# Decoder block on eight cores: x gathered only as far as a core's own tokens, all attention scores ahead of the gate projection, pooled channels by shifted sums

## The chip, the cores and the metric

One Trainium2 chip, all 8 cores, one launch. Each core computes 64 of the 512 tokens, and cores don't exchange anything. The metric is the device time in microseconds of the slowest core.

## The reference, cut to what matters

```
xn   = rmsnorm(x, g_pre1) * (1 + scale1) + shift1          # shift, scale, gate = silu(c) @ w_ada + b_ada
proj = xn @ w_in      # [pool channels 512 | q latent 256 | kv latent 128 | rope key 32 | gate A | gate B]
y_pool = pool(windows 2, 4, 8, 16; causal mean over the window, minus the token; per-group 128x128; scale) @ w_pool_o
y_mla  = causal latent attention (8 heads, 64 + 32 rotary, keys of all earlier tokens) @ w_mla_o
h = x + gate1 * rmsnorm((sigmoid(gate_a) * y_pool + sigmoid(gate_b) * y_mla) @ w_out, g_post1)
xn2 = rmsnorm(h, g_pre2) * (1 + scale2) + shift2
y2  = PEER: 8 heads, product keys 2 x 128, top 16 of 16384 experts; sum of gate * gelu(xn2 . u[e]) * v[e]
out = h + gate2 * rmsnorm(y2, g_post2)
```

All float32. A token's keys are the tokens up to itself; the mask makes every later one -inf.

## The kernel before, in words

**Data.** A core's tokens are 64 b to 64 b + 63, b its number. The host lays x out in an order of the core's own: first the window (16 tokens of the past and the 64 of its own), then all other tokens ascending. In the chip x is `xa`, four pieces of 128 tokens, transposed (features on partitions), [128, 4, 8, 128]. All 512 tokens are loaded and projected, also those after the core's last one; the mask, from a row of the key's places (`token`) and a column of the query's place (`place`), hides them.

**The stream.** All weights come through `ring`, eight slots of 1 MB (128 rows of 8 KB). `STREAM` (lines 57 to 66) is the fixed order of 50 blocks: "A" blocks (w_ada) and "W" blocks (w_in and the later projections), j = 0 to 7 A0 to A7; 8, 9 W0, W1 (pool channels); 10 to 13 A8 to A11; 14, 15 W2, W3; 16, 17 W4, W5; 18, 19 A12, A13; 20, 21 W6, W7; 22, 23 A14, A15; 24, 25 W8, W9; 26 to 29 A16 to A19; then the output and query projections, and last A20 to A23. SP issues them in that order (line 340), and before block j it waits until block j - 8 was used: DVE's `s_ada` for an A block, PE's `s_wused` for a W block. So the order of slots freed is A0, A1, ..., with W0 for j = 16, W1 for 17, A8 to A11 for 18 to 21, W2 and W3 for 22 and 23, W4 and W5 for 24 and 25, A12 and A13 for 26 and 27, W6 and W7 for 28 and 29. Between the blocks SP also issues x (piece 0 after A0, pieces 1 to 3 after A3, line 345), the latent weights (349), tables, `wkT` and rows (351 to 353, after A7), and the routing keys (357).

**DVE** turns each A block into a partial sum of the modulation (`ada_block`, line 595, four instructions), in the order of a handwritten list between its other work: A0 to A3, the first norm (`xw`, lines 638 to 646), A4 to A7, latents, norms and rotary keys, A8, then A9, A10, mask (720), A11, the softmax (724 to 729), copies of the transposed probabilities (732) and of the pooled channels (734), A12, copy of the attention output `oT` (737), A13, A14 and so on to A19.

**PE** in its own order: c transposed (876), x rows transposed, the squares of the window, column sums of A0 to A7, latents of all 512 tokens (`latents`, `q_latents`, `kv_bias`, line 917 and 867), `pool_half(0)`, query up projection, transposes of the keys (1007, 1011), `pool_half(1)`, absorbed queries (`wkT`), key places into bank 7, three `score_rope`, `gate_half(0,0)`, `score_latent` of three pairs and both for the fourth, `gate_half(0,1)`, transposes of the probabilities (1046), the four band matmuls, context, the grouped pool map, attention output, `gate_half(1,0)` and so on. Scores of a pair of heads fill one bank of 512 columns; a float32 matmul shows as two instructions. `pool_half` multiplies with the window as stationary operand (80 columns) and 512 weight columns moving; the band matrix, [80, 4, 64], then does window mean and subtraction.

**ACT** copies banks, takes squares of x (439), scales `xa` (449), does the exponentials (475). **POOL** clears and fills constants (365 to 374), adds squares (381, 391), spreads the shift (386), and then issues one gather of 128 experts' rows (8 KB each) for each of 64 slots, into eight buffers `raw` (406, 416); the first waits for the first routing result `eidx` (819). For each slot DVE takes the dot product (844), ACT the gelu and gate, PE the sum.

The lines the change touches, as they stand:

```
            for p in range(PAIRS):                                      # DVE
                dve.wait_ge(s_att, p + 1)
                link(v.tensor_tensor(bank[2 + p][:], bank[2 + p][:], mask[:], ALU.add))
                v.tensor_reduce(nmax[:, p:p + 1], bank[2 + p][:], AX_X, ALU.max, negate=True).then_inc(s_max, 1)
            for p in range(3):                                          # PE
                score_rope(p, True, False)
            gate_half(0, 0)
            pe.wait_ge(s_qa, 1)
```

## Time and profile before

| | us |
|---|---|
| three runs | 391.65, 390.53, 389.95; median 390.53 |
| the profiled execution | 391.65 |
| its slowest core, first to last instruction (core 2) | 389.9 |
| all cores | 384.4 to 389.9 |
| busy on core 2: PE / DVE / ACT / POOL | 247.8 / 223.8 / 105.8 / 87.3 |
| moved by DMA per core | 126.8 MB, mean 325 GB/s |

The page describes core 2. The profiled execution's own time is its longest span and 1.75 us around it. In the slices a digit is tenths of a slice of 9.7 us.

### The profile page before, as it was taken

The page shows a single profiled execution, that of the slowest core. Times are in us where ns is not written, and L with a number is a line of the kernel's source. Part 1 is how long each engine was busy: PE and PEld are TensorE (multiplying, and loading weights), DVE is VectorE, ACT ScalarE, POOL GpSimd, SP SyncE. Part 2 cuts the span into 40 slices and gives each one's busy share as a digit, 9 for nine tenths or more (in the row PEclk, how much of TensorE's full clock was granted, in tenths as well). Part 3 has the DMA queues.
Part 4 walks back from the last instruction along what each step waited for, and adds up shares of the span by engine and source line. Part 5 has one row for each costly group of instructions (what it writes and reads, how often), then busy time and mean ns, then how long its engine had stood idle before and what let it go on. Part 6 is the DMA issues. An engine that isn't in the chain of part 4 may idle for free.

```text
span 389.9 us, 3113 instructions; the slowest of 8 cores (384.4 to 389.9 us)
## 1 busy us (share of the span) xinstructions
PE 247.8 (64%) x969; PEld 96.7 (25%) x969; DVE 223.8 (57%) x470; ACT 105.8 (27%) x292; POOL 87.3 (22%) x92
## 2 busy tenths in 40 slices
PE   0729589999870974895527456456664466576874
PEld 0629585434310222453101001011000110000111
DVE  2779727918699313080499666984338734444352
ACT  1342212104300021141406232062321622223333
POOL 4024020000000000007114544226332162323400
PEclk9999877869995888699555856858555585555897
DMA  7999999999889999999999999999999999999991
GB/s 188 312 372 330 307 367 325 343 339 326 288 278 323 345 345 338 348 349 349 344 315 326 341 339 346 345 327 346 349 329 324 334 340 334 340 345 343 342 355 67
DMA packets 18134, 126.77 MB, mean 325 GB/s; under 512 B 2035, under 2 KB 2307, under 8 KB 3523
## 3 DMA queue, kind: packets, MB, share of 16 engines
q0 software_dynamic: 9648, 67.11, 50.6%
q1 hardware_dynamic: 8290, 59.30, 45.3%
q10 hardware_dynamic: 180, 0.16, 0.1%
q8 instruction: 8, 0.13, 0.1%
q14 instruction: 8, 0.07, 0.1%
HBM read 126.31 MB, written 0.26 MB: 325 GB/s over the span
## 4 chain that ended last, share of the span: by engine, by line
DMA 42%; PE 25%; DVE 22%; ACT 5%; issue 2%; POOL 2%; SPq 0%; POOLq 0%; DVEq 0%
DMA raw<-in_expert_uv,eidx 29%; PE bank L867 22%; DVE mod L595 10%; DMA ring<-in_wstream 8%; DMA raw<-in_expert_uv,last_idx 4%; DVE raw L844 3%; PE bank L917 2%; POOL raw L406 1%; ACT wd L560 1%; ACT L552 1%; ACT L538 1%; ACT wg L556 1%; DVE xw L646 1%; DVE cand L815 1%; DVE cand L812 1%
## 5 line engine op out<-in xcount | busy, mean ns | idle before, releaser
L867 PE MATMUL bank<-raw,wd 128*64 128x512 f32 x256 | 106.7, 947 | 82.6 <-ACT wd L560 79.8
L844 DVE SCALAR_TENSOR_TENSOR raw<-raw,xn2d 128x1024 f32<-128x1024 f32 x64 | 77.8, 1225 | 85.7 <-DMA raw<-in_expert_uv,eidx 83.1
L406 POOL DMA_INDIRECT raw<-in_expert_uv,eidx x61 | 67.0, 1098 | 234.2 <-DVE eidx L819 121.2
L595 DVE SCALAR_TENSOR_TENSOR mod<-ring,csm,mod 128x512 f32<-128x512 f32 x96 | 73.0, 760 | 8.8 <-DMA mod<-in_b_ada 3.8
L867 PEld LDWEIGHTS bank<-raw,wd 128*64 128x64 f32 x256 | 19.3, 189 | 167.0 <-ACT wd L560 154.2
L552 ACT ACTIVATE gel<-actv 128x1 f32<-128x1 f32 x64 | 12.9, 201 | 127.5 <-DVE raw L844 127.5
L867 PE MATMUL bank<-ring,xw 128*64 128x512 f32 (+1 forms) x80 | 26.9, 698 | 0.0
L560 ACT ACTIVATE wd<-keep,wg 128x64 f32<-128x64 f32 x64 | 22.2, 348 | 2.1
L556 ACT ACTIVATE wg<-gate,gel 128x1 f32<-128x1 f32 x64 | 18.8, 294 | 2.1
L867 PE MATMUL bank<-ring,xn2T 128*64 128x256 f32 x128 | 17.6, 436 | 0.7 <-ACT xn2T L520 0.7
L917 PE MATMUL bank<-latw,xa 128*128 128x160 f32 x64 | 12.3, 354 | 4.8 <-ACT xa L449 4.8
L917 PEld LDWEIGHTS bank<-latw,xa 128*128 128x128 f32 x64 | 11.4, 235 | 4.9 <-issue 4.9
L867 PEld LDWEIGHTS bank<-ring,xn2T 128*64 128x64 f32 x128 | 10.3, 158 | 7.5 <-issue 3.4
L867 PEld LDWEIGHTS bank<-ring,xw 128*64 128x64 f32 (+1 forms) x80 | 8.0, 165 | 16.8 <-issue 16.8
L867 PE MATMUL bank<-ones,mod 128*128 128x1 f32 x32 | 5.8, 303 | 8.4 <-DVE mod L595 8.4
L867 PE MATMUL bank<-ring,ypT 128*64 128x512 f32 x16 | 5.0, 784 | 9.6 <-DMA ring<-in_wstream 9.6
L867 PE MATMUL bank<-ring,mT 128*64 128x512 f32 x32 | 8.8, 700 | 0.9 <-ACT mT L495 0.7
L381 POOL TENSOR_TENSOR sqx<-sqx 128x512 f32<-128x512 f32 x3 | 3.9, 1289 | 20.9 <-ACT sqx L439 20.6
L761 DVE RECIPROCAL stat<-stat 128x1 f32<-128x1 f32 x3 | 0.5, 164 | 13.7 <-ACT stat L507 13.7
L775 DVE MAX8 top_v<-sc 128x8 f32<-128x128 f32 x8 | 1.9, 283 | 11.0 <-ACT sc L533 11.0
L449 ACT ACTIVATE xa<-xa,mcol 128x512 f32<-128x512 f32 x8 | 5.1, 708 | 11.6 <-DVE mcol L608 11.6
L867 PEld LDWEIGHTS bank<-ones,mod 128*128 128x128 f32 x32 | 5.5, 260 | 9.0 <-DVE mod L595 9.0
(192 smaller groups left out, 268.3 us busy)
## 6 DMA issues: line engine op xcount, KB each, us to landing
ring<-in_wstream SPq DMA_DIRECT2D x50, 1024.0 KB, 16.9
latw<-in_lat_w SPq DMA_DIRECT2D x2, 832.0 KB, 25.4
tab<-in_tab SPq DMA_DIRECT2D x1, 1571.5 KB, 36.3
xa<-in_xa SPq DMA_DIRECT2D x1, 1536.0 KB, 20.5
key_sb<-in_keys SPq DMA_DIRECT2D x1, 1024.0 KB, 19.2
raw<-in_expert_uv,eidx POOLq DMA_INDIRECT x61, 19.9
xa<-in_xa SPq DMA_DIRECT2D x1, 512.0 KB, 10.3
wkT<-in_k_upT SPq DMA_DIRECT2D x1, 256.0 KB, 34.5
```

The costliest lines, as they stand in the source:

```text
L381: nc.gpsimd.tensor_tensor(sqx[:, 0, :], sqx[:, 0, :], sqx[:, k, :], ALU.add).then_inc(s_sqs, 1)
L406: nc.gpsimd.indirect_dma_start(raw[:, n % NB].rearrange("p a d -> p (a d)"), None, expert_uv, index).then_inc(s_got[n % NB], 16)
L449: a.activation(xa[:, :, k, :], xa[:, :, k, :], ACT.Copy, scale=mcol[:, 0, k:k + 1]).then_inc(s_xs, 1)
L538: a.activation(gexp[:, 1, :], gexp[:, 0, :], ACT.Exp).then_inc(s_ge, 1)
L552: a.activation(gel[:, col], actv[:, col], ACT.Gelu_apprx_tanh).then_inc(s_gelu, 1)
L556: a.activation(wg[:, col], gate[:, p % 2, k:k + 1], ACT.Copy, scale=gel[:, col]).then_inc(s_wg, 1)
L560: a.activation(wd[:, n % NWD, :], fold[:, 0:TOK], ACT.Copy, scale=wg[:, col]).then_inc(s_wd, 1)
L595: last = v.scalar_tensor_tensor(m, ring[:, ring_slot("A", i), k, :], csm[:, 2, 4 * kh + k:4 * kh + k + 1], m, ALU.mult, ALU.add)
L646: v.tensor_scalar(xw[:, k, :], xw[:, k, :], mcol[:, 0, k:k + 1], mcol[:, 1, k:k + 1], ALU.mult, ALU.add).then_inc(s_xn, 1)
L844: v.scalar_tensor_tensor(raw[:, n % NB, 0, :], raw[:, n % NB, 0, :], 1.0, xn2d[:].rearrange("p e n -> p (e n)"), ALU.mult, ALU.mult, accum ...
L867: return nc.tensor.matmul(o, l, r, start=bool(first), stop=bool(last))
L917: return nc.tensor.matmul(o, l, r, start=bool(clears), stop=bool(last), skip_group_check=True)
```

## The change

- `x_first` (piece 0) is read as before. Pieces 1 to 3 come from `x_rest`, [384 rows, 1024], by three indirect gathers that POOL issues, row index from `x_idx`. `x_idx` comes with `cg` (its 3 more rows, transposed by PE, copied by DVE). For pieces that hold no token before the core's last one, all indices are 384, over the bound of 383, and such rows are skipped; `xa[:, 1:4]` is cleared by DVE first. Pieces kept: none for blocks of tokens 0 and 1, one for 2 and 3, two for 4 and 5, three for 6 and 7.
- Cores take token blocks in the order 0, 7, 1, 6, 2, 5, 3, 4: cores 0 and 2 keep no piece, 4 and 6 one, 5 and 7 two, 1 and 3 three. The host puts the output back in order.
- PE: `pool_half(1)` after the key places; then for each pair rope, latent and a product of the identity with the mask, all into the pair's bank; then `gate_half(0,0)`, the transposes, `gate_half(0,1)`. `kv_bias(4..7)` follows all of `q_latents(4..7)`.
- `pool_half` has the weights stationary and the window moving: 16 products of 128x128 with 80 columns in each half. Band matrix and band matmuls go. ACT copies the channels (own tokens, and the past with a factor of 0 on the first block) before the exponentials. POOL makes sums over 2, 4, 8 and 16 tokens by four shifted additions, two multiplications by 1/count and one subtraction.
- DVE: mask ahead of A9 and A10, no mask additions, A11 between the third and the fourth pair's reduction, A13 ahead of the copy `oT`, no copy of the pooled channels.

```diff
-X_AFTER = (("A", 0), ("A", 3))
+X_AFTER = ("A", 0)
...
+BLOCK_OF = (0, 7, 1, 6, 2, 5, 3, 4)
...
@@ sync
-                    sp.dma_start(xa[:, c, :, :], xa_in[:, c, :, :]).then_inc(s_x[i], 16)
+                if (kind, b) == X_AFTER:
+                    sp.dma_start(xa[:, 0, :, :], x_first).then_inc(s_x[0], 16)
@@ gpsimd
             nc.gpsimd.memset(mod[:, 2:6, :], 0.0).then_inc(s_zero_r, 1)
+            pool.wait_ge(s_xidx, 1)
+            pool.wait_ge(s_zero_x, 1)
+            for c in range(1, KCH):
+                index = bass.IndirectOffsetOnAxis(ap=x_idx[:, c - 1:c], axis=0)
+                nc.gpsimd.indirect_dma_start(xa[:, c, :, :].rearrange("p k n -> p (k n)"), None, x_rest, index,
+                                             bounds_check=(KCH - 1) * P - 1, oob_is_err=False).then_inc(s_x[1], 16)
...
+            pool.wait_ge(s_xps, 2)
+            own = slice(PAST, WIN)
+            boxes = [xpool, box, box2, box, box2]
+            for i in range(4):
+                w = 2 ** i
+                o = boxes[i + 1][:, i - 1:, 2 * w - 1:WIN] if i % 2 else boxes[i + 1][:, i:, 2 * w - 1:WIN]
+                first = i - 1 if i and i % 2 == 0 else i
+                t = boxes[i]
+                if i:
+                    pool.wait_ge(s_box, i)
+                nc.gpsimd.tensor_tensor(o, t[:, first:, 2 * w - 1:WIN], t[:, first:, w - 1:WIN - w], ALU.add
+                                        ).then_inc(s_box, 1)
+            pool.wait_ge(s_box, 4)
+            nc.gpsimd.tensor_tensor(mx[:, 0:4:2, :], box[:, 0:4:2, own], inv_n[:, 0:4:2, :], ALU.mult).then_inc(s_box, 1)
+            nc.gpsimd.tensor_tensor(mx[:, 1:4:2, :], box2[:, 0:3:2, own], inv_n[:, 1:4:2, :], ALU.mult).then_inc(s_box, 1)
+            pool.wait_ge(s_box, 6)
+            nc.gpsimd.tensor_tensor(mx[:], mx[:], xpool[:, :, own], ALU.subtract).then_inc(s_mx, 1)
@@ scalar
+            act.wait_ge(*multiplied(W_POOL + 1))
+            pooled = bank[6][:, 0:POOL_G * WIN].rearrange("p (g n) -> p g n", g=POOL_G)
+            a.activation(xpool[:, :, PAST:WIN], pooled[:, :, PAST:WIN], ACT.Copy).then_inc(s_xps, 1)
+            a.activation(xpool[:, :, 0:PAST], pooled[:, :, 0:PAST], ACT.Copy, scale=past).then_inc(s_xps, 1)
...
-            a.activation(xpool[:], bank[6][0:WIN, :], ACT.Copy).then_inc(s_xps, 1)
@@ vector
             v.memset(mod[:, 0:2, :], 0.0).then_inc(s_zero_c, 1)
+            v.memset(xa[:, 1:KCH, :, :], 0.0).then_inc(s_zero_x, 1)
             dve.wait_ge(s_ctr, 1)
+            v.tensor_copy(x_idx[:], bank[7][:, 2 * ND:CGR]).then_inc(s_xidx, 1)
...
+            dve.wait_ge(s_keypos, 1)
+            v.tensor_scalar(mask[:], bank[7][:], place, -1e30, ALU.is_gt, ALU.mult).then_inc(s_mask, 1)
             ada_block(9)
             ada_block(10)
-            dve.wait_ge(s_keypos, 1)
-            link(v.tensor_scalar(mask[:], bank[7][:], place, -1e30, ALU.is_gt, ALU.mult))
-            ada_block(11)
             for p in range(PAIRS):
+                if p == PAIRS - 1:
+                    ada_block(11)
                 dve.wait_ge(s_att, p + 1)
-                link(v.tensor_tensor(bank[2 + p][:], bank[2 + p][:], mask[:], ALU.add))
                 v.tensor_reduce(nmax[:, p:p + 1], bank[2 + p][:], AX_X, ALU.max, negate=True).then_inc(s_max, 1)
...
-            dve.wait_ge(s_band, 1)
-            v.tensor_copy(mx[:], bank[6][:, 0:POOL_G * TOK].rearrange("p (g t) -> p g t", g=POOL_G)).then_inc(s_mx, 1)
             ada_block(12)
+            ada_block(13)
             dve.wait_ge(s_op, 1)
...
-            ada_block(13)
@@ tensor
             def pool_half(kh):
                 w = weights(W_POOL + kh)
                 for j in range(4):
-                    last = matmul(bank[6][0:WIN, :], xw[:, 4 * kh + j, :], w[:, j, :], kh + j == 0, kh and j == 3)
+                    for g in range(POOL_G):
+                        last = beside(bank[6][:, g * WIN:(g + 1) * WIN], w[:, j, g * P:(g + 1) * P], xw[:, 4 * kh + j, :],
+                                      kh + j + g == 0, kh and j == 3)
                 last.then_inc(s_wused, 1)
...
-            pool_half(1)
...
+            pool_half(1)
             pe.wait_ge(s_qrot, 1)
...
-            for p in range(3):
+            pe.wait_ge(s_qa, 1)
+            for p in range(PAIRS):
                 score_rope(p, True, False)
+                score_latent(p, False, False)
+                if p == 0:
+                    pe.wait_ge(s_mask, 1)
+                matmul(bank[2 + p][:], ident, mask[:], False, True).then_inc(s_att, 1)
             gate_half(0, 0)
-            pe.wait_ge(s_qa, 1)
-            for p in range(3):
-                score_latent(p, False, True).then_inc(s_att, 1)
-            score_rope(3, True, False)
-            score_latent(3, False, True).then_inc(s_att, 1)
-            gate_half(0, 1)
             for p in range(PAIRS):
                 pe.wait_ge(s_pn, p + 1)
...
                 last.then_inc(s_ptr, 1)
-            pe.wait_ge(s_xps, 1)
-            for g in range(POOL_G):
-                last = matmul(bank[6][:, g * TOK:(g + 1) * TOK], xpool[:, g * P:(g + 1) * P], band[0:WIN, g, :], True, True)
-            last.then_inc(s_band, 1)
+            gate_half(0, 1)
```

## Rows read from the trace of the kernel before

**Rows 1.** The page, core 2: DMA busy tenths, rate in 40 slices, the stream's queue.

```profile
DMA  7999999999889999999999999999999999999991
GB/s 188 312 372 330 307 367 325 343 339 326 288 278 323 345 345 338 348 349 349 344 315 326 341 339 346 345 327 346 349 329 324 334 340 334 340 345 343 342 355 67
q1 hardware_dynamic: 8290, 59.30, 45.3%
```

**Rows 2.** The chain that ended last, core 2: start us, us, what.

```profile
128.17 16.70 DMA ring<-in_wstream
```

**Rows 3.** Spans and granted clocks by core.

```profile
core 0: 389.3 us, clock 0.721
core 1: 387.2 us, clock 0.725
core 2: 389.9 us, clock 0.735
...
core 7: 388.2 us, clock 0.693
```

**Rows 4.** Windows: busy us by engine, PEclk, DMA share, GB/s; core 2, 2, 3.

```profile
74.40:84.60 10.20, 10.20 (x19) 3.28 (x20) 4.42 (x6) 0.93 (x1) 0.00 (x0) 0.50 1.00 341
...
105.00:110.00 5.00, 5.00 (x26) 1.38 (x24) 4.79 (x7) 0.00 (x0) 0.00 (x0) 1.00 0.52 147
...
105.00:110.00 5.00, 4.01 (x16) 1.04 (x12) 4.79 (x7) 0.60 (x1) 0.00 (x0) 0.88 0.99 385
```

**Rows 5.** Core 0, ring issues on SP that began before 66 and before 79.

```profile
L340 SPq DMA_DIRECT2D ring<-in_wstream x17: 327/655/4050, 0.8 to 59.9; - x17
...
L340 SPq DMA_DIRECT2D ring<-in_wstream x22: 327/432/4050, 0.8 to 76.0; - x22
```

**Rows 6.** Windows of core 0 (two), core 1 and core 7.

```profile
0.00:79.90 79.90, 53.47 (x310) 40.11 (x310) 55.59 (x96) 20.00 (x40) 15.38 (x25) 0.94 0.97 321
...
71.50:78.30 6.80, 5.53 (x12) 1.41 (x13) 4.33 (x6) 0.00 (x0) 0.00 (x0) 0.50 1.00 343
...
0.00:79.90 79.90, 53.73 (x310) 40.88 (x311) 54.36 (x96) 20.00 (x40) 14.37 (x25) 0.94 0.97 320
...
0.00:79.90 79.90, 53.39 (x309) 39.60 (x309) 54.62 (x96) 20.00 (x40) 15.37 (x25) 0.81 0.96 319
```

**Rows 7.** Groups of POOL by form, core 2: busy us, mean ns | idle before.

```profile
L406 POOL DMA_INDIRECT raw<-in_expert_uv,eidx x61 | 67.0, 1098 | 234.2 <-DVE eidx L819 121.2 <-PE bank L867 108.7 <-issue 4.3
...
L381 POOL TENSOR_TENSOR sqx<-sqx 128x512 f32<-128x512 f32 x3 | 3.9, 1289 | 20.9 <-ACT sqx L439 20.6
```

**Rows 8.** Timeline of core 2, DVE and ACT: start us, us, instruction [idle before].

```profile
18.45 3.12 DVE L595 SCALAR_TENSOR_TENSOR mod<-ring,csm,mod 128x512 f32<-128x512 f32 x4 [0.30 <-DMA ring<-in_wstream]
...
23.22 3.10 DVE L595 SCALAR_TENSOR_TENSOR mod<-ring,csm,mod 128x512 f32<-128x512 f32 x4
...
24.90 4.27 ACT L439 ACTIVATE sqx<-xa 128x512 f32<-128x512 f32 x8 [6.45 <-DMA xa<-in_xa]
```

**Rows 9.** Timeline of PE: core 2 (first three rows), then core 0.

```profile
13.31 3.54 PE L867 MATMUL bank<-sqw,ones 128*128 128x80 f32 x16
...
53.30 0.55 PE L917 MATMUL bank<-xw,latw 128*128 128x64 f32 x4
53.69 0.62 PE L867 MATMUL bank<-latw,shift_bc 128*128 128x160 f32 x2
...
63.01 3.60 PE L867 MATMUL bank<-ring,xw 128*80 128x512 f32 x8
66.53 2.00 PE L867 MATMUL bank<-qh,wkT 64*128 64x64 f32 x16
68.46 1.12 PE L867 MATMUL bank<-rows,ones 1*128 1x512 f32 x2
...
79.88 2.84 PE L867 MATMUL bank<-kvT,qa 128*128 128x512 f32 x6
82.66 1.12 PE L867 MATMUL bank<-krT,qh 64*128 64x512 f32 x2
```

**Rows 10.** Timeline of DVE, core 0.

```profile
81.12 0.70 DVE L724 TENSOR_TENSOR bank<-bank,mask 128x512 f32<-128x512 f32 x1 [5.11 <-PE bank L867]
```

More of the change, by code:

```diff
@@ L85 @@
 for _name, _n in (("wq", 2 * HEADS * QK), ("rope_k", KCH * ROPE), ("wgr", POOL_G * P), ("wv", HEADS * VH),
[L86 removed]
+                  ("inv", POOL_G * TOK), ("gkv", KV_LORA), ("rope_q", TOK), ("psc", POOL_G), ("gq", 2), ("place", 1), ("past", 1)):
     TAB[_name] = slice(TABW, TABW + _n)
@@ L118, in build @@
         wv = tab[:, TAB["wv"]].rearrange("p (h n) -> p h n", h=HEADS)
-        band = tab[:, TAB["band"]].rearrange("p (g n) -> p g n", g=POOL_G)
+        inv_n = tab[:, TAB["inv"]].rearrange("p (g n) -> p g n", g=POOL_G)
+        past = tab[:, TAB["past"]]
         gkv = tab[:, TAB["gkv"]]
@@ L963, in _ @@
                 q_latents(k)
+            for k in range(4, 8):
                 kv_bias(k)
@@ L1194, with inv_count @@
     rope_q = np.concatenate([cos, cos, sin, -sin], 1)
-    def band(first):
-        b = np.zeros((WIN, POOL_G, TOK), f)
-        for g, w in enumerate((2, 4, 8, 16)):
-            for t in range(TOK):
-                n = min(first + t + 1, w)
-                b[PAST + t - n + 1:PAST + t + 1, g, t] = f(1) / f(n)
-                b[PAST + t, g, t] -= f(1)
-        return b
+    def inv_count(first):
+        counts = [np.minimum(first + np.arange(TOK) + 1, w).astype(f) for w in (2, 4, 8, 16)]
+        return f(1) / np.concatenate(counts)
     x = a["x"][0]
@@ L1222, in own @@
     def own(core):
-        first = core * TOK
+        first = BLOCK_OF[core] * TOK
         mine = slice(first, first + TOK)
@@ L1253 @@
     r = run_bass_kernel_spmd(nc, in_maps, core_ids=list(range(CORES)))
-    rows = np.stack([r.results[core]["out_0"].reshape(2, TOK, HALF) for core in range(CORES)])
+    rows = np.stack([r.results[BLOCK_OF.index(b)]["out_0"].reshape(2, TOK, HALF) for b in range(CORES)])
     return rows.transpose(0, 2, 1, 3).reshape(1, SEQ, D)
```

39 lines of the change are left out of this document (23 added, 16 removed).

## The prediction

> **What bounds the kernel now.** I read the page's slices first: after the start the 16 DMA engines are busy in every slice at some 340 GB/s, while PE, DVE, ACT and POOL never fill the span [rows 1]. The kernel is a pipe of 126.8 MB; of this q1, the SP queue with the weight stream, is 59.3 MB. The chain says the same: late in the first half its longest piece is a ring block that takes 16.7 us from issue to landing, because megabytes stand ahead of it [rows 2]. So a core's time is its bytes over its rate, plus every microsecond in which its queue is empty. An edit that only shortens an engine's work is worth nothing unless it keeps the queue fed. The query by core gives 384.4 to 389.9 us, the even cores 0 and 2 last [rows 3]. The profiled execution took 391.65 us, 1.75 over its longest span and 1.1 over the median of 390.53; I forecast the difference and put it on the median.
>
> Second, windows of two neighbours: in 105 to 110 us core 2 ran dry (147 GB/s, DMA share 0.52) and core 3 rose to 385 [rows 4]. An empty queue is thus possible even now, and costs core 2 (338 - 147) x 5 / 338 = 2.8 us. Where it comes from is in the code: SP issues blocks in a fixed order, each waits until the block eight places before it was used, and one late release holds all behind it.
>
> Third, the queue's account for core 0. Issued so far less delivered so far is what is in flight. Aside from the ring it gets 2.10 MB of x, 1.70 of latent weights, 1.61 of tables, 0.26 of wkT and 0.04 of small things: 5.71. By 76.0 us 22 blocks of 1.049 are issued [rows 5], 28.78 MB in all. Delivered by 79.9: 321 GB/s x 79.9 = 25.65 [rows 6]. In flight 3.1 MB, 9 us of work. That is the slack on which this change draws.
>
> **The change part by part.** *x.* A piece is 128 rows of 4 KB, 0.524 MB. Cores 0 and 2 get none of three, 4 and 6 one, 5 and 7 two, 1 and 3 all. At 338 GB/s, the rate of the full slices [rows 1], that is 4.7, 3.1, 1.55 and 0 us less. The clear of xa (3072 columns on DVE) and three issues of about 1.10 us on POOL [rows 7] lie in the first 10 us, where DVE waits for the bias; POOL's next work waits for ACT: 0. What they cost if that cover fails is their sum, up to 6 us of start, which I don't expect.
>
> *Where the pieces land.* They stood behind A3 in one queue; now they are issued at some 6 to 9 us on another and share the engines with A1 to A3. On core 2, A2 began at 18.45, having waited 0.30 for its landing, A3 at 23.22; x landed at 24.90 [rows 8]. With three pieces ahead A3 lands no earlier than x did, 24.9, so DVE is at least 1.7 us late; if A2 too waits for all three, its landing moves 1.57 MB / 0.34 = 4.6 us, less what DVE loses anyway. DVE runs from there to 46 us nearly without a gap, so the delay reaches the attention. Bounds 1.7 and 4.6; I take 3 on cores 1 and 3, 2 on two-piece cores, 1 on one-piece cores (nearer the case where both queues share evenly), 0 without.
>
> *PE up to the scores.* pool_half(1) (3.60 us) moves behind the absorbed queries (66.53 to 68.46) and the key places (1.05) [rows 9]. Its four products of 512 columns become 16 of 80; the nearest row, products with the same 128x128 weights and 64 columns, starts 4 instructions in 0.39 us (53.30 to 53.69 on core 2) [rows 9], so 32 take 3.1 us; the 80-column row on sqw, 16 in 3.54, bounds it at 7.1 [rows 9]. I take 3.1: W1 is then used at 69.3 instead of 66.6. The first half saves 0.3, which the q chain on DVE absorbs. Later kv_bias: 0, its reader still follows it.
>
> *The scores.* Before: three key-rope products, gate_half(0,0), then the rest. Now 12 products in a row, four of them mask products. A product of 512 columns takes 2.78 / 3 = 0.93 (79.88 to 82.66), up to 1.05 where it stands alone [rows 9]; at 0.95 the twelve are 11.4 us. But core 0's clock stood at 0.50 (1.2 GHz) from 71.5 to 78.3 [rows 6], and after the change the scores stand there: 3.4 us more. Third pair ready at 69.2 + 9 x 0.95 + 3.4 = 81.2. DVE's four mask adds (0.70) [rows 10] go; it reduces (0.7), and only then comes ada_block(11), four instructions, 3.1 us [rows 8]. **A11 is released at 85.0, not at 76.0.** W7 and everything behind it waits on SP for that.
>
> *The pools.* 4 band matmuls, one ACT and one DVE copy go. POOL does seven operations: at 128x512 in 1.29 us [rows 7] they are at most 9 us, from 70 on, and their result is read past 91: 0. If POOL were 12 us late, PE would wait at the grouped product.
>
> *After the scores* the gate half of 3.6 us moves behind the transposes, and A13 no longer waits for the attention output: W6 is released near 102 as before, but A17 some 7 us earlier. Core 2's dry stretch (2.8 us) goes; on the other cores nothing was dry there: 0.
>
> **The sum.** When W7 is due, 21 blocks are issued: 22.02 + 5.71 = 27.73 MB. Core 0 by 85.0: delivered 25.65 + 5.1 x 0.34 = 27.38. It would have 0.35 in flight with all of x, but has 1.57 less to move, so it is dry for 1.22 / 0.34 = 3.6 us: gain 4.7 - 3.6 = 1.1, 388.2. Core 7 (2 pieces): 0.7 later, plus 2: by 87.7 delivered 319 x 79.9 = 25.49 + 2.65 = 28.14 [rows 6]; short by 0.41 + 0.52, 2.7 us against 1.55 saved: 1.2 slower, 389.4. Core 1 (3 pieces): 1.9 later plus 3, less 1.7 for its shorter stretch at 0.50: by 88.1, 320 x 79.9 = 25.57 + 2.79 = 28.36, short 0.63: 1.9 us slower, 389.1. So the saved bytes turn into an emptier queue. The slowest core is then a two- or three-piece one at 389.4, against 389.9 (core 2, with its hole) or 389.3 (core 0) now: 0.5 less or 0.1 more. I take the middle, 0.2 less, and forecast 390.53 - 0.2 = **390.3 us**. Which core gets a long stretch at the low clock is left to rival C.
>
> Here a page speaks for the change. Core 3's 385 GB/s beside a dry core 2 shows that neighbours draw on one store [rows 4]. The Trainium skill (HBM Reference, Specifications (TRN2)) says that a pair of cores shares its domain's bandwidth, about 358 GB/s each when both stream, some 425 when one does. By that rule 1.57 MB less in each pair would help the full core too; that is rival B below, and the trace agrees in direction, with 385 instead of 338.
>
> **The rivals.** *A, the queue never empties.* If the clock does not fall in the scores (or A11 is released by 81), core 0 keeps 4.7, core 7 1.55, core 1 0.7 from its neighbour's early end; the slowest is then some 387.2 of 389.9: 387.8 us. For it: 0.35 MB is little from nothing, an error of 3 us decides. Against: cores 0 and 2 both fell to 0.50 in 71 to 75 us [rows 4, 6], whatever the order of work since. Chance 0.25.
> *B, the pair is one pool.* 1.57 MB less at 2 x 338 GB/s is 2.3 us on both cores, wherever the bytes were: 388.2. Against: a fair share only passes on what one leaves, 47 GB/s [rows 4]. Chance 0.08.
> *C, slower: the scores at 1.2 GHz.* Core 2's low stretch was 10.2 us (74.4 to 84.6) [rows 4], 5.1 lost instead of 3.4, and its W1 was used 4.9 us after core 0's. Its A11 would come at 74.2 + 8.6 + 5.1 + 3.8 = 91.7, with 25.5 + 11.8 x 0.34 = 29.5 MB delivered: short 1.77 + 1.57, dry for 9.8 us against 4.7 + 2.8 saved, so 392.2. Core 1 with core 2's stretch: 389.1 + 3.4 = 392.5. That is 2.5 us over 389.9, 393.0 on the median. It decides from some 2 us over my release time. Chance 0.27.
> *D, no difference:* skipped rows still take the engines, or the slowest core is a full one that loses and gains nothing: 390.5. Chance 0.05. The forecast has 0.35.
>
> **The numbers.** 0.5% (1.95 us, about what can be told from no change) puts the bounds at 388.6 and 392.5. Faster: A nearly whole, B in half, a little of the forecast, 0.29. Slower: two thirds of C and the upper end of the forecast (a delay of 4.6 instead of 3 adds 1.6 us, the pool bound of 7.1 adds more), 0.27. Same 0.44. The range from A's 387.4 to C's 393.6 leaves out about 2 in 10.
>
> **What would show it.** Right: on SP the issue of W7 near 85 us, the GB/s row with a hole at 81 to 86 on light cores, none at 105 on any; DVE's A3 1.7 to 4.6 us later on cores 1 and 3 and not at all on 0 and 2; q0 with 1.57 MB more on core 1 and nothing more on core 0; PE's twelve products 11 us at clock 1.00 and up to 20 at 0.50. Wrong: no hole (A), or equal gains in a pair (B); a hole before 70 us, which would mean that x shares worse than thought, or POOL's last operation past 91.

## The result and the profile after

The changed kernel is slower: a median of 399.16 us (four executions, 395.78 to 400.85) against 390.69 on the same chip, a ratio of 1.019 with an interval of 1.015 to 1.024. The forecast of 390.3 was wrong, and the time lies outside its range of 387.4 to 393.6 as well. In some executions, of the kernel before too, a pair of neighbouring cores takes some 10 us longer, and the ratios and counts below leave those out. The execution that was profiled is the shortest of the four; what made the others 3 to 5 us longer is not on record.

The page of the changed kernel, its slowest core 2: PE's granted clock, the rate in 40 slices, the two large queues.

```profile
span 394.0 us, 3221 instructions; the slowest of 8 cores (385.6 to 394.0 us)
...
PEclk9999866679997689699555855858555585555799
...
GB/s 236 321 335 341 348 352 298 13 298 261 324 338 344 352 344 341 343 345 333 308 345 331 350 331 353 339 339 340 322 341 330 348 321 343 351 329 345 327 346 104
...
q0 software_dynamic: 10080, 67.11, 50.1%
q1 hardware_dynamic: 8146, 57.73, 43.5%
```

Set this beside [rows 1]. The stream's queue moved 1.57 MB less, as the change says. But the eighth slice, 69 to 79 us, holds 13 GB/s where before it held 343. One slice at 13 is 9.5 us of an empty pipe, twice what core 2's 1.57 MB were worth.

Spans and clocks by core, to be read against [rows 3].

```profile
core 0: 385.6 us, clock 0.763
core 1: 389.7 us, clock 0.735
core 2: 394.0 us, clock 0.740
core 3: 389.8 us, clock 0.757
core 4: 386.0 us, clock 0.763
core 5: 391.9 us, clock 0.712
core 6: 390.8 us, clock 0.745
core 7: 393.2 us, clock 0.724
```

Cores 0 and 2 read equally few bytes, and one is the fastest core and the other the slowest. Before, all eight lay within 5.5 us; now they lie within 8.4, and a launch lasts as long as its slowest core. So the question is what parts core 0 from core 2. Windows of both (us, then busy time of PE, PEld, DVE, ACT and POOL, PEclk, DMA share, GB/s); core 0 first:

```profile
70.00:75.00 5.00, 5.00 (x15) 2.01 (x15) 4.82 (x6) 1.87 (x3) 3.32 (x5) 1.00 0.66 220
75.00:80.00 5.00, 5.00 (x12) 1.65 (x10) 1.32 (x3) 1.55 (x4) 1.30 (x3) 1.00 1.01 418
80.00:85.00 5.00, 5.00 (x18) 1.60 (x18) 4.79 (x10) 1.55 (x4) 0.00 (x0) 1.00 0.73 223
```

```profile
55.00:65.00 10.00, 9.32 (x60) 8.92 (x60) 7.56 (x24) 2.49 (x12) 0.00 (x0) 0.50 0.96 335
...
70.00:75.00 5.00, 5.00 (x30) 4.24 (x29) 3.99 (x6) 0.41 (x1) 0.00 (x0) 0.77 0.01 3
75.00:80.00 5.00, 5.00 (x11) 2.32 (x11) 3.06 (x4) 1.87 (x3) 2.78 (x6) 0.50 0.28 97
...
90.00:95.00 5.00, 5.00 (x22) 1.48 (x21) 4.75 (x12) 0.78 (x2) 0.00 (x0) 1.00 0.51 162
```

Core 0's PE runs at 1.00 and its queue has two shallow holes. Core 2's PE stands at 0.50 (1.2 GHz of 2.4) in 55 to 65 and again in 75 to 80, and its queue is empty for ten microseconds. What the clock does to the releases is in PE's timeline: the pool halves and the first scores, core 0 and then core 2.

```profile
57.03 3.75 PE L953 MATMUL bank<-xw,ring 128*128 128x80 f32 x32
...
66.80 3.80 PE L953 MATMUL bank<-xw,ring 128*128 128x80 f32 x32
70.53 1.12 PE L903 MATMUL bank<-krT,qh 64*128 64x512 f32 x2
```

```profile
56.84 7.06 PE L953 MATMUL bank<-xw,ring 128*128 128x80 f32 x32
...
70.76 5.38 PE L953 MATMUL bank<-xw,ring 128*128 128x80 f32 x32
76.07 2.07 PE L903 MATMUL bank<-krT,qh 64*128 64x512 f32 x2
```

And the stream's issues on SP (count; duration min/median/max, first and last start in us): the 18th block waits for W1, the 22nd, W7, for A11. Core 0, then core 2 up to 77 us and up to 93 us, to be read against [rows 5].

```profile
L350 SPq DMA_DIRECT2D ring<-in_wstream x22: 327/399/2616, 0.8 to 83.3; - x22
```

```profile
L350 SPq DMA_DIRECT2D ring<-in_wstream x19: 327/424/2433, 0.8 to 76.5; - x19
...
L350 SPq DMA_DIRECT2D ring<-in_wstream x22: 327/427/2433, 0.8 to 92.1; - x22
```

A11 was released at 83.3 on core 0 and at 92.1 on core 2, against 76.0 and 79.0 before. But the long empty stretch of core 2 stands ahead of A11. Its 17th block was issued at 63.9 us, and the 18th waits for W1, which PE had used only at 76.1 (before the change at 71.5; on core 0 at 70.5 and before at 66.6). From 69 us on nothing was left to move. The second, shorter hole, at 90 us, is the one that waits for A11.

PE itself is hardly behind. In both kernels core 2's chain of waits stands on PE in this part of the span, and the transposes of the probabilities begin within 0.6 us of each other (start us, us, what; before, then after). What core 2 lost here is in its queue.

```profile
94.29 1.90 PE bank L1046 x16
```

```profile
94.89 1.90 PE bank L1084 x16
```

### The profile page after: what moved, and what is told of

Same layout as the page of the kernel before. It is cut to its first block, busy times and chain, and to the rows that moved or that the text cites. A ratio compares the mean times of both kernels' runs of the same rounds, so it can differ in the third digit from the quotient of the medians.

```text
span 394.0 us, 3221 instructions; the slowest of 8 cores (385.6 to 394.0 us)
## 1 busy us (share of the span) xinstructions
PE 251.6 (64%) x1017; PEld 105.7 (27%) x1017; DVE 224.7 (57%) x467; ACT 105.9 (27%) x293; POOL 97.8 (25%) x102
## 4 chain that ended last, share of the span: by engine, by line
DMA 39%; PE 30%; DVE 20%; ACT 5%; issue 2%; POOL 1%; SPq 0%; DVEq 0%; POOLq 0%
DMA raw<-in_expert_uv,eidx 29%; PE bank L903 23%; DMA ring<-in_wstream 6%; DVE mod L631 6%; PE bank L953 5%; DMA raw<-in_expert_uv,last_idx 4%; DVE raw L880 4%; POOL raw L439 1%; DVE xw L684 1%; ACT wd L596 1%; ACT wg L592 1%; ACT L574 1%; DVE cand L851 1%; DVE cand L848 1%; PE bank L1116 1%
## 5 line engine op out<-in xcount | busy, mean ns | idle before, releaser
L903 PE MATMUL bank<-raw,wd 128*64 128x512 f32 x256 | 104.8, 928 | 84.0 <-ACT wd L596 82.2
L439 POOL DMA_INDIRECT raw<-in_expert_uv,eidx x61 | 68.6, 1124 | 210.4 <-PE bank L903 108.6
L903 PE MATMUL bank<-ring,xn2T 128*64 128x256 f32 x128 | 16.3, 412 | 0.7 <-ACT xn2T L556 0.7
L903 PE MATMUL bank<-ring,xw 128*64 128x512 f32 x64 | 16.2, 652 | 0.0
L953 PE MATMUL bank<-xw,ring 128*128 128x80 f32 x64 | 12.4, 384 | 0.0
L953 PEld LDWEIGHTS bank<-xw,ring 128*128 128x128 f32 x64 | 12.1, 295 | 0.8 <-issue 0.8
L482 ACT ACTIVATE xa<-xa,mcol 128x512 f32<-128x512 f32 x8 | 5.1, 709 | 11.4 <-DVE mcol L644 11.4
L797 DVE RECIPROCAL stat<-stat 128x1 f32<-128x1 f32 x3 | 0.5, 164 | 13.4 <-ACT stat L543 13.4
L449 POOL DMA_INDIRECT raw<-in_expert_uv,last_idx x6 | 6.5, 1079 | 5.8 <-PE bank L903 4.9
```

The lines of the kernel that those rows point to most:

```text
L439: nc.gpsimd.indirect_dma_start(raw[:, n % NB].rearrange("p a d -> p (a d)"), None, expert_uv, index).then_inc(s_got[n % NB], 16)
L449: nc.gpsimd.indirect_dma_start(raw[:, n % NB, i, :], None, half_rows, index).then_inc(s_last[t][i], 16)
L482: a.activation(xa[:, :, k, :], xa[:, :, k, :], ACT.Copy, scale=mcol[:, 0, k:k + 1]).then_inc(s_xs, 1)
L903: return nc.tensor.matmul(o, l, r, start=bool(first), stop=bool(last))
L953: return nc.tensor.matmul(o, l, r, start=bool(clears), stop=bool(last), skip_group_check=True)
```

## The experiments

In all, 18 variants ran. First a view of my own over their profiles, one execution of each, since it carries the reading: for each core, how many microseconds between 60 and 100 us PE stood at the low clock, added up from the PEclk column. "Long" is a sum of 8 us or more, which can be two stretches; the spans are means of the cores of each sort.

```
kernel                       cores long   span long   span others
before                          1 of 8      389.9        387.2
x, A13 and W1 variants          3 of 48
pools alone                     4 of 8      388.8        386.4
x and pools                     4 of 8      387.7        385.1
the change                      4 of 8      392.5        387.8
the change, x by SP             5 of 8      392.7        384.5
the change, W1 early            2 of 8      394.2        387.8
the change, A11 early           5 of 8      392.6        386.3
the change, both early          5 of 8      393.8        390.4
the change, no mask products    6 of 8      393.3        386.8
scores alone                    0 of 8                   387.6
mask products alone             1 of 8      392.5        388.3
order of scores alone           5 of 8      389.9        386.0
the change, pools undone        2 of 6
```

(The second line is six kernels, all with pool halves of 512 columns and the scores in their old order: x alone, A13 alone, W1 late with and without the early mask, x with A13, and the last one below. The last line covers six cores. The gathers behind A3, told below, are not in the table: their work runs 11 to 16 us later. By this sum they have 5 of 8, with no single stretch over 7 us in it.)

**Putting the change's late releases back.** Three versions of the changed kernel: pool_half(1) ahead of the absorbed queries, A11 ahead of the reductions, and both.

```diff
+            pool_half(1)
             pe.wait_ge(s_wk, 16)
...
-            pool_half(1)
             pe.wait_ge(s_qrot, 1)
```

> The changed kernel with the second half of the pool channels back ahead of the absorbed queries. Theory Q (the loss is an empty stream queue between 65 and 95 us, because W1 and A11 are released late): W1 is used 3 us earlier, the hole at 70 to 76 us shrinks by about as much, the time falls by 2 to 3 us from 399.2. Rival X (the loss comes from the gathers of x, which make the first A blocks and so the whole attention late): no change, within 1 us. Rival K (longer stretches at the low clock, whatever the order): no change beyond noise.

```diff
             ada_block(10)
+            ada_block(11)
             for p in range(PAIRS):
-                if p == PAIRS - 1:
-                    ada_block(11)
```

> The changed kernel with A11 back ahead of the reductions. Theory Q: W7 goes out 4 to 6 us earlier, the hole at 80 to 90 us goes, the time falls by 2 to 4 us; the hole at 70 to 76 stays. X and K: no change, within 1 us.

> Both edits. Theory Q: both holes shrink, 393 to 395, 4 to 6 us below the changed kernel. X and K: no change, within 1 us.

Measured: 1.0124 [1.0086, 1.0162], 1.0144 [1.0107, 1.0181] and 1.0096 [1.0064, 1.0128]. The first two give back 0.7 and 0.5 points of the 1.9, both together 1.0. The intervals are too wide to say whether they add up. An early pool_half(1) also meets a wait that the prediction had not seen. The mask is made ahead of A9 and A10 and needs the key places from PE, and these stand behind pool_half(1) once that is early. DVE stood in it for 3.9 to 6.6 us on the cores of the first and the third version. Below it is shown in a version of the kernel before.

**Undoing x.** All of x by SP behind A3, as in the kernel before, and the rest of the change kept.

```diff
+                if (kind, b) == ("A", 3):
+                    sp.dma_start(xa[:, 1:KCH, :, :]..., x_rest...).then_inc(s_x[1], 16)
```

> The changed kernel with pieces 1 to 3 of x read whole by one transfer on SP behind A3, as before the change; everything else as changed. Rival X: back to 391 or less. Theory Q: the cores that read all three pieces get their 3 to 4 us of delay back, which refills their queue by 1 MB, the others carry 1.57 MB more but are short of work less; the slowest core gains 1 to 3 us: 396 to 398. K: no change.

Measured: 1.0117 [1.0098, 1.0136], so the gathers bear some 0.8 points of the loss inside the change. Here the two sorts of cores stand clearest apart, since all cores read the same bytes: three without a stretch took 382.7 to 386.1 us, five with 8 to 21 us of it 390.3 to 394.1.

**Each part alone, on the kernel before.**

> The kernel before with the gathers of x and the order of cores alone. Theory S: the three-piece cores are 3 us late in DVE's chain, which the 3 MB in flight absorb; the others have up to 1.57 MB less: 389 to 390.5. Rival X: 395 or more. Rival M: 391 to 392.

> The kernel before with the pools by shifted sums alone. Theory S and X: 390 to 391.5, no change: PE's products take 3.8 instead of 3.6 us at the high clock, band matmuls and a DVE copy go. Rival M: up to 392.

> The kernel before with the order of scores, mask product, A11, A13 and gate halves alone; x and the pools as before. Theory S (the loss comes from this part: W1, A11 and the gate blocks are released late, the stream queue runs empty at 70 to 90 us, and then each microsecond at the low clock counts): 395 to 398, nearly the whole loss. Rival X (the late first A blocks behind the gathers): 391, no loss. Rival M (no part alone loses; the parts together overdraw the queue): 392 to 393.

> x and pools together, scores as before: the changed kernel with only its scores part undone. Theory S: 389 to 391. Rival X: 395 or more. Rival M: 393.

The edits are the diff's own hunks. Measured: x alone 1.0034 [1.0000, 1.0069]; pools alone 1.0057 [1.0023, 1.0092]; x and pools 1.0083 [1.0057, 1.0108]; of the scores alone only two executions count, 391.77 and 392.55 us, against a median of 390.44 before. No part is worth 1.9%, and the sum of the three falls short of it too.

One piece of the change has no run of its own. The regrouping of `kv_bias(4..7)` is in none of the parts alone, and the versions with the scores or with the pools undone put it back as well.

The x part alone shows what became of the saved bytes. Means over nine executions by core, against the kernel before: cores 0 and 2 shorter by 2.3 and 2.4 us, cores 1 and 3 longer by 2.4 and 1.6. In five of the nine the slowest was core 1 or 3, which save nothing, and with x and A13 in nine of eleven. Their x comes late, too. ACT's squares of x on core 1 of the changed kernel began at 28.36; before, they began at 24.87.

```profile
28.36 4.26 ACT L472 ACTIVATE sqx<-xa 128x512 f32<-128x512 f32 x8 [12.22 <-DMA xa<-in_x_rest,x_idx]
```

**The scores part in two.** On the kernel before: the mask products alone, with the early mask; then the order alone, with the mask adds kept on DVE.

```diff
+            dve.wait_ge(s_keypos, 1)
+            v.tensor_scalar(mask[:], bank[7][:], place, -1e30, ALU.is_gt, ALU.mult).then_inc(s_mask, 1)
             ada_block(9)
             ada_block(10)
...
-                score_latent(p, False, True).then_inc(s_att, 1)
+                score_latent(p, False, False)
+                matmul(bank[2 + p][:], ident, mask[:], False, True).then_inc(s_att, 1)
```

> The kernel before with one thing of the scores part: the mask is added by four products on PE instead of four adds on DVE, and made ahead of A9; the order of scores and gates is kept. Theory L (the reserve is overdrawn by every microsecond that PE or DVE works longer ahead of the releases of W1 to W7, and the loss of a core follows its low-clock time from then on): 3.8 us of products at full clock stand ahead of the release of W4 and later, nothing ahead of A11; mean of the cores +0.5 us, slowest +1 (391.7). Rival O (the order alone does the harm): no difference, 390.7. Rival H (the twelve products one after another draw the clock down): here they are parted by a gate half, so no difference either.

```diff
-            for p in range(3):
-                score_rope(p, True, False)
-            gate_half(0, 0)
             pe.wait_ge(s_qa, 1)
+            for p in range(PAIRS):
+                score_rope(p, True, False)
+                score_latent(p, False, True).then_inc(s_att, 1)
+            gate_half(0, 0)
```

> The kernel before with the other thing of the scores part: all eight score products stand ahead of gate_half(0,0), and gate_half(0,1) behind the transposes; the mask adds, A11 and pool_half(1) stay where they were. Theory L: W2 and W3 are released some 4 us later (5 products) and W4, W5 some 8 us later, while A11 is not later; mean of the cores +1 us, slowest +2 (392.7), more spread between cores. Rival O: this alone has the whole harm of the scores part. Rival N (releases behind A11 have slack): 390.7, and the mask products have it.

Measured: 1.0117 [1.0061, 1.0172] and 1.0065 [1.0035, 1.0095]. The order has a price of its own: W2 is released 2.5 to 14 us later, and five cores had a long low stretch. The first looked like a price of the products and was something else. DVE's timeline of core 0 in that run shows it:

```profile
72.75 0.75 DVE L719 TENSOR_SCALAR mask<-bank,tab 128x512 f32<-128x512 f32 x1 [5.26 <-PE bank L867]
73.42 9.40 DVE L596 SCALAR_TENSOR_TENSOR mod<-ring,csm,mod 128x512 f32<-128x512 f32 x12
```

DVE stood 5.26 us in a wait for the key places, with A9 and A10 landed and queued behind it; A11 was released at 82.8 instead of 76.0. In the changed kernel the same wait is 0.41 us on core 0, because pool_half(1) was moved behind the key places, and 2.28 us on cores 2, 6 and 7, whose first pool half ran at the low clock. The prediction did not see this wait.

**A13 alone, and the gathers later.** Both on the kernel before.

```diff
             ada_block(12)
+            ada_block(13)
             dve.wait_ge(s_op, 1)
             v.tensor_copy(oT[:], bank[6]...)
-            ada_block(13)
```

> The kernel before with ada_block(13) ahead of the copy of the attention output, and nothing else: the step of the change that I credited with the end of core 2's dry stretch at 105 to 110 us. Theory L: A17 is issued some 5 us earlier, the dry stretch goes, the core that had it gains up to 2.8 us and the others nothing; slowest 389.7, 1 us faster. Rival R (the dry stretch is rare, or W6 comes late in its place): 390.7.

```diff
+            pool.wait_ge(*ring_ready("A", 3))
             for c in range(1, KCH):
                 nc.gpsimd.indirect_dma_start(...)
```

> The kernel before with the gathers of x alone, but issued only once A3 has landed (in the change they are issued at some 8 us and share the engines with A1 to A3). Theory L: DVE's A3 is not late on any core, cores 0 and 2 still have 1.57 MB less; x lands at most 4 us later than before on cores 1 and 3, under DVE's A3; light cores 2 to 3 us shorter than before, cores 1 and 3 at most 1 longer (2 longer with the early gathers), slowest 390.0, in any case under the 392.65 of the early gathers. Rival R (a light core's gain is paid by its neighbour or by an emptier queue wherever the gathers stand): cores 1 and 3 again 2 us longer, slowest 392.

A13 alone: 0.9982 [0.9964, 1.0001], about 0.7 us, and no core of its profile had a dry stretch at 105 to 110. The gathers behind A3 were a bad miss of my expectation: 1.0325 [1.0292, 1.0359], every core 7 to 14 us longer. Its core 0 reads no row of the three pieces, and yet (queue: packets, MB, share; issues: engine, count, us to landing, in 0 to 50 us):

```profile
q0 software_dynamic: 432, 0.00, 0.5%
...
xa<-in_x_rest,x_idx POOLq DMA_INDIRECT x3, 10.7
```

Gathers that move nothing take 10.7 us from issue to landing, the median of the three. Issued at 20.3 to 23.3 they let the squares of x begin at 35.50 on core 0. This run also gives the exchange rate of the kernel: x 11 and 16 us late and the 18th block issued 13.5 and 14.8 us late on cores 0 and 1, the kernel 12 us longer. Here a delay that all releases shared was paid almost in full.

**W1 late, and the mask early.** On the kernel before, pool_half(1) behind the key places; then the mask ahead of A9 as well.

> The kernel before with pool_half(1) behind the absorbed queries and the key places, and nothing else. W1 is released some 3 us later, A11 is not (key places come 3.6 us earlier, which A9 and A10 do not need). Theory L, priced now by the runs so far (a delay of all releases by 11 to 14 us cost 12, so what is beyond the reserve is paid in full; small delays are paid by the cores that a long stretch at the low clock hits): mean of the cores +0.3 us, slowest +1 (391.7). Rival O (only the delay of A11 and what follows counts): 390.7. Rival P (the release of W1 is the whole of the harm): 395 or more.

> As the run before it, with the mask made ahead of A9 and A10 as in the change (DVE then waits for the key places with A9 and A10 in the ring behind it; they wait 5.3 us on core 0 of the run with mask products, where the key places stand behind pool_half(1), and 0.4 us here and in the change, where they stand ahead of it). Theory L: W1 3 us later, the rest within 1 us, so as the run before it, 391.7. It tells whether the cost of the mask products on their own (1.0117) was this wait, which the change avoids: then this one is not above 1.005. Rival H (the products draw the clock down): says nothing against that, but then the low-clock time in 60 to 100 us is as before here.

Measured: 1.0003 [0.9984, 1.0023] and 1.0016 [0.9992, 1.0040]. W1 released 2 to 5 us later costs nothing by itself: no core of either profile had 8 us at the low clock in 60 to 100 us, and A11 was not late with it (76.3 to 78.9 in the first). The second has the early mask without the wait, so the order of the mask was not what cost 1.0117 above. The products without the wait are in the scores alone (two executions at 1.003 and 1.005) and in a run below (1.0030 with x and the late scores beside them), which leaves the wait as the likely cause of the 1.0117. That is argued: no run has the wait and not the products.

**The change without its mask products.** The mask is left out of the scores, so that keys after the token are attended to.

```diff
-                score_latent(p, False, False)
-                matmul(bank[2 + p][:], ident, mask[:], False, True).then_inc(s_att, 1)
+                score_latent(p, False, True).then_inc(s_att, 1)
```

> The changed kernel without its four mask products (the mask is left out of the scores: keys after the token are attended to), all else kept. The third pair is ready 2.9 us earlier at full clock, A11 is released that much earlier, W2 3.8. Theory L: the kernel gives back what lies beyond the reserve: slowest 3 us shorter than the change's 396 to 399, that is 393 to 396. Rival O (the order of gates behind scores and W1's release do it alone): within 1 us of the change, 396 to 399. Rival H (the twelve products in a row draw the clock down): less low-clock time in 60 to 100 us than 6 us a core, and 392 or less.

Measured: 1.0174 [1.0136, 1.0212]. Four products of a microsecond are gone, and nothing came back that can be told from 1.019 [1.015, 1.024]. Of its cores, 0 and 4 differ most. Spans, then windows of core 0, then of core 4:

```profile
core 0: 395.7 us, clock 0.726
...
core 4: 386.5 us, clock 0.730
```

```profile
80.00:85.00 5.00, 5.00 (x6) 1.47 (x6) 1.05 (x2) 0.78 (x2) 1.59 (x3) 0.50 1.01 303
85.00:90.00 5.00, 5.00 (x6) 1.02 (x5) 1.68 (x3) 1.41 (x4) 0.00 (x0) 0.50 0.97 326
90.00:95.00 5.00, 5.00 (x13) 1.44 (x14) 4.43 (x10) 0.93 (x4) 0.00 (x0) 0.64 0.66 247
95.00:100.00 5.00, 5.00 (x32) 2.62 (x30) 2.79 (x6) 1.20 (x2) 0.00 (x0) 1.00 0.44 170
```

```profile
80.00:85.00 5.00, 5.00 (x23) 1.72 (x23) 4.75 (x11) 1.31 (x4) 0.00 (x0) 1.00 1.00 292
85.00:90.00 5.00, 5.00 (x31) 2.39 (x29) 4.68 (x9) 1.20 (x2) 0.00 (x0) 1.00 0.98 320
90.00:95.00 5.00, 4.63 (x18) 2.49 (x16) 3.33 (x5) 0.33 (x2) 0.00 (x0) 1.00 1.00 416
95.00:100.00 5.00, 3.87 (x32) 1.53 (x32) 2.96 (x5) 2.96 (x6) 0.00 (x0) 1.00 1.03 424
```

The mean clock of the two is the same, 0.726 and 0.730, so a core's mean says nothing here; it is the place of the stretch that matters. Five of the eight cores had one low stretch of 20.5 us over all eight score products, core 0 one of the same length behind an earlier one, and released A11 at 87.5 to 92.4 us; cores 4 and 7 had none and released it at 82.8 and 83.5.

**The change with its pools undone.** Half-matmuls of 512 columns, band products and copies as before; x and the scores as in the change, but `kv_bias(4..7)` in its old order too.

```diff
-                    for g in range(POOL_G):
-                        last = beside(bank[6][:, g * WIN:(g + 1) * WIN], w[:, j, g * P:(g + 1) * P], xw[...], ...)
+                    last = matmul(bank[6][0:WIN, :], xw[:, 4 * kh + j, :], w[:, j, :], ...)
```

> The changed kernel with the pools alone undone: half-matmuls of 512 columns with the tokens as weights, band products, and the copy of their result on DVE. In the run without mask products six cores had 20.5 us at the low clock in 60 to 100 us and released A11 at 87.5 to 92.4, two had none and released it at 83: with it a core took 390 to 396 us, without it 387. Theory T (the pool half as 16 products of 80 columns leads into the long low stretch: none of the scores-alone run's cores had more than 7 us): at most 8 us of low clock on any core here, slowest 392 to 393, ratio 1.003 to 1.007. Theory L (the loss is the sum of the parts, whichever: x 0.3%, pools 0.6%, order of scores 0.65%): 394.2, ratio 1.010. Rival O (the late order of scores makes long stretches in any case): several cores with 14 us or more, ratio 1.013 or more.

Measured: 1.0030 [1.0011, 1.0049]. This is the run that settles the most: without the new pools the change costs 0.3%, with them 1.9%. The order of `kv_bias` went back with them, so its share of the 1.6 points is not parted from theirs; nor are the parts of the pools (form of the halves, band products, copies, POOL's sums) parted from each other by time.

The new form's own time is small at full clock: 3.75 us a half instead of 3.61. What differs is how long a low stretch lasts that runs into it. I counted, in windows of 1 us, the low stretches that began between 51 and 60 us, while PE worked on the latents, 3 to 5 us ahead of the first pool half. The gathers behind A3 are left out again. There are 28 on the 64 cores with the new form and 28 on the 86 with the old. With four products of 512 columns they lasted 6.5 to 6.8 us (17 of them) or 10.0 to 10.2 (11), and a half that they reached took 4.8 to 6.4 us. With 16 products of 80 columns 3 ended before the half; the other 25 all lasted 13.4 to 13.7 us, and the half took 7.06. On core 2 such a stretch went from 54.0 to 64.0 us before and from 52.2 to 65.9 in the change. It is so in the pools alone as well (three cores, 13.5 to 13.7), so it takes neither x nor the scores nor `kv_bias`. The form does not begin the stretch, which stands ahead of it; the stretch lasts longer with it.

By the sum of the table, the kernels with the new form had long low time on 35 of 64 cores, those with the old form and the old order of the scores on 5 of 64 (the order alone is in neither group: 5 of 8; scores alone and pools undone 2 of 14). So the form is not the only thing that places a stretch. In the old order long low time went with 2.4 to 2.6 us more on a core (the lines "pools alone" and "x and pools"); in the new one, where A11 and W2 to W5 wait for all eight or twelve products, with 3 to 8.

**What was worth keeping.** The two parts that looked best, x and A13; then the same with the first of the three pieces read by SP behind A3 on every core, and two gathers left.

> The two parts that looked best alone, on the kernel before: the gathers of x, as in the change, and ada_block(13) ahead of the copy of the attention output. Theory L: the light cores' 1.57 MB stay a gain, cores 1 and 3 stay 2 us longer since their x lands 3 us late, the dry stretch at 105 to 110 us goes: mean of the cores 385.6, slowest 389.5, about that of A13 alone (389.6), not better. Rival R (the two add up): 388.7 or less. Rival S (the x part's spread of the cores wins): 392.0.

```diff
+                if (kind, b) == ("A", 3):
+                    sp.dma_start(xa[:, 1, :, :]..., x_rest[0:P, :]).then_inc(s_x2, 16)
...
-            for c in range(1, KCH):
+            for c in range(2, KCH):
```

> The best version so far (gathers of x and A13 early, 389.5) with the first of the three pieces of x read by SP behind A3 on all cores, and two gathers left. Cores 0 and 2, which had 4 to 5 us to spare, read 0.52 MB more; on cores 1 and 3 the squares of x began 3.5 us late (28.4 instead of 24.9) with three gathers. If the bytes of the gathers delay x, two pieces bring it to some 26.5 and cores 1 and 3 gain 1 us: slowest 388.8. Rival F (a gather takes 10.7 us from issue to landing even with nothing to read, and the SP piece lands behind A3 as before): x no earlier than 28, 389.5. Rival S (the slowest core is by now set by the clock, not by x): 389.5 too, with x at 26.5.

Measured: 0.9971 [0.9949, 0.9994] and 0.9928 [0.9903, 0.9953]; medians 389.48 and 388.46 us. The last is faster than both kernels. On its core 1 the squares of x begin within 0.4 us of the kernel before again, and the queue stays full where the change had 226 and 197 GB/s (ACT's timeline; windows):

```profile
25.27 4.27 ACT L453 ACTIVATE sqx<-xa 128x512 f32<-128x512 f32 x8 [7.56 <-DMA xa<-in_x_rest]
```

```profile
70.00:75.00 5.00, 5.00 (x17) 2.19 (x17) 4.79 (x7) 1.88 (x2) 0.00 (x0) 0.91 1.00 339
75.00:80.00 5.00, 5.00 (x17) 1.43 (x14) 3.03 (x5) 0.00 (x0) 0.00 (x0) 0.75 1.02 349
```

How much of its gain over the run before it is the third piece stays open: the two ran on different chips, the means of cores 1 and 3 are equal within 0.2 us (386.1 and 386.1, then 385.9 and 386.0), and only the slowest of eight fell, from 387.6 to 386.8.

## Why the prediction was wrong

**What bounds the kernel** held. Core 2 lost its time while its queue was empty, not on PE.

**The release of A11** came out near, in part by luck. It was forecast at 85.0 on core 0, 87.7 on core 7 and 88.1 on core 1; it came at 83.3, 91.1 and 87.5. Cores 0 and 1 had no low stretch in the scores. Without the 3.4 and 1.7 us that the sum gave them for it, it says 81.6 and 86.4, so the rest of the sum was 1.7 and 1.1 us short and the two errors met. Core 1 was forecast at 389.1 us and took 389.7. Core 0 took 385.6, not 388.2; its low stretch was not there, and its queue refilled at 418 GB/s.

**The hole came ahead of A11.** The sum looked at one release only. It had W1 used at 69.3 us and gave that no price. But until W1 is used only 17 blocks are issued. With the 5.71 MB beside them, less 1.57 MB of x, that is 21.97 MB, and at the prediction's own 321 GB/s they are through by 68.4 us. So the hole stood at 69 to 79 us on core 2, waiting for W1, and not at 81 to 86; a second one waited for A11. Together they are some 12 us of an empty queue on core 2, against the 9.8 of rival C.

**The step that failed is the last line before the sum: "Which core gets a long stretch at the low clock is left to rival C."** Rival C had the mechanism, a low clock over this work that makes the release late, and it came near with core 2's A11 at 91.7 and its span at 392.2; they were 92.1 and 394.0. But I priced it as the chance that something befalls one core, 0.27, from a profile in which one core of eight had a stretch of 10 us. The time is that of the slowest of eight. In this launch four of eight had such a stretch, in the six versions with the new pool form and the late scores 27 of 48, and at a half for each core, if the cores are independent, a launch without any is one in 256. So C was not a rival but the forecast, and its upper end (one stretch of 10.2 us) was too low as well: stretches of 13 to 20 us were met, and three of the four executions took 399 to 401 us.

**The term behind it is the pool halves.** I priced 16 products of 80 columns by their own time, 3.1 us with a bound of 7.1; the rows show 3.75, and 7.06 at the low clock. That size is right within the bounds. What I set at nothing, by not asking, is what this form does to the clock around it. A low stretch that runs into it lasts 13.4 to 13.7 us instead of 6.5 to 10.2, and 1.6 of the 1.9 points go when the pools (and with them the order of `kv_bias`) are undone. Why the stretch lasts longer is not shown. Neither is what starts it, nor why the order alone met long stretches while all of the scores part did not. The form keeps the weight loads busier (PEld 8.92 of 10 us in 55 to 65 on core 2, against 4.54 on core 3 of the scores alone, which stood at the low clock for most of it) with fewer columns for each load, but no run parts the loads from the columns.

**The pieces of x.** The direction was right, the place only in part. I had A3 late by 1.7 to 4.6 us on cores 1 and 3. DVE began A3 at 22.33 on core 1 (22.29 before) and at 23.23 on core 3 (20.04 before), so it was late on core 3 alone; x itself was late on both, by 3.5 and 4.8 us. On core 0 the squares began at 23.73, only 0.8 us earlier than before, although there was nothing to read. The saved bytes, forecast at 4.7 us, were a gain of 2.3 and 2.4 us on cores 0 and 2 with x alone, but of 4.3 and 5.4 with A13 early beside it, where A13 alone gave these cores 0.8 and nothing. These are launches on different chips, but they suggest that the bytes are worth about what was forecast where the queue stays fed behind them.

**DVE's wait for the key places** was missing from the list of added waits, although it stands in the diff. In the change it costs 0.4 us on core 0 and 2.3 on core 2; there the queue waited for W1 in that time, so little hangs on it, but a version with pool_half(1) early meets 4 us or more of it.

**A13.** "Core 2's dry stretch goes" was right: no core ran dry at 105 to 110, and alone it is worth 0.2%, though the interval just reaches 1.

**The pools on POOL** were right at nothing: their last operation ended at 76.4 us on core 0 and 81.3 on core 2, well before 91. W6 "near 102 as before" was right on core 0 (101.7) and wrong on core 2 (112.2, against 107.7 before).

**Rivals.** A needed a clock that does not fall in the scores. That held on cores 0, 1, 3 and 4, but there A11 still came at 83.3 to 87.7, and of A's 4.7 us core 0 gained 3.7; on cores 1 and 3 nothing was gained. B is not shown: in the change the full cores 1 and 3 lost; in the last version they were 2.2 and 1.0 us shorter than in the kernel before beside it, A13's share included, which leaves something of it open. D's first half is excluded: on core 0 the skipped gathers moved 0.00 MB and their packets took 0.5% of the engines in 0 to 50 us. Its second half, a full core that is last, was met in x alone.

## What to carry to other kernels

When the time is that of the slowest of several cores, a stretch that meets one core in eight before and one in two after is the forecast and not a tail: ask first how often each core meets it, and only then what it costs. Price a new form of a matmul not only by its duration but by the clock on which the work behind it will run, and keep releases that feed the queue off that stretch. Price every release in the queue's order, not only the last one: the hole stands at the first that comes after the queue is through. And a saving that falls on cores which are not the last is worth nothing until the cores that are the last are no longer delayed by it.

## What the runs showed of the hardware

Three indirect gathers whose rows are all skipped still make 432 packets and take 10.7 to 11.4 us from issue to landing (median of the three) while the stream's queue is full, against 13.5 to 14.6 with 1.57 MB.

A low stretch of PE's clock that ran into the first pool half lasted 13.4 to 13.7 us on 25 cores with 16 products of 80 columns in it, and 6.5 to 10.2 us on 28 cores with four of 512.

A core whose neighbour has a hole in its queue draws more: core 0 took 418 GB/s in 75 to 80 us while core 1 took 197; in the run without mask products core 4 took 424 in 95 to 100 while core 5 took 275. The second pair's row:

```profile
95.00:100.00 5.00, 5.00 (x25) 2.01 (x24) 4.67 (x7) 0.62 (x2) 0.00 (x0) 1.00 0.92 275
```

The Trainium skill (HBM Reference, Specifications (TRN2)) gives about 425 GB/s for one core when its partner is idle; the trace shows 418 and 424, but beside partners that still took 197 and 275, so no run here shows an idle one. A hole in one core's queue can thus be partly made good while its neighbour has one; that this is why core 0 lost less than the sum said is likely and not shown.
